# Moving one of four weight-quarter sums of a Strassen-like block from GpSimd to VectorE

### What is the reference?

```python
def squared_relu_mlp(h, w_up, w_down):
    return jnp.square(jax.nn.relu(h @ w_up)) @ w_down
...
for i in range(DEPTH):            # DEPTH = 2
    ...
    h = rms_norm(x, ffn_pre_g[i])
    x = x + rms_norm(squared_relu_mlp(h, w_up[i], w_down[i]), ffn_post_g[i])
```

### What does the change do?

The in-place difference w11 - w21 leaves GpSimd's list of sums, which has three operations a block now. VectorE makes it with the same operands, in front of the rest of T1, after a wait for GpSimd's three sums (s1 reads the old w21). ScalarE's head of T3 waits for VectorE's difference on a semaphore of its own.

```diff
-SUMS, FIRSTS, JOINS = 4, 2, 4
-SUM_OF = {P_T2: 2, P_T1: 1, P_T3: 4, P_A22: 3}
+SUMS, FIRSTS, JOINS = 3, 2, 4
+SUM_OF = {P_T2: 2, P_T1: 1, P_A22: 3}
...
+        mixed_difference = sem("mixed_difference")
...
                     nc.gpsimd.tensor_tensor(s4_sb, w12, s2_sb, ALU.subtract).then_inc(mixed_sum, 1)
-                    nc.gpsimd.tensor_tensor(w21, w11, w21, ALU.subtract).then_inc(mixed_sum, 1)
...
                 if i in SUM_OF:
                     act.wait_ge(mixed_sum, of_block(b, SUMS, SUM_OF[i], ii))
+                elif i == P_T3:
+                    act.wait_ge(mixed_difference, of_block(b, 1, 1, ii))
...
             def mixed_rest(b, i, ii=0):
 
+                if i == P_T1:
+                    upper = quarters(2 * (b % 2))
+                    dve.wait_ge(mixed_sum, of_block(b, SUMS, SUMS, ii))
+                    nc.vector.tensor_tensor(upper[:, :, P:2 * P], upper[:, :, 0:P], upper[:, :, P:2 * P],
+                                            ALU.subtract).then_inc(mixed_difference, 1)
                 dve.wait_ge(mixed_hi, of_block(b, PRODUCTS, i + 1, ii))
```

### Where does the old version spend its time?

One profiled execution on the slowest core, in us unless ns is written; L12 is line 12 of the kernel. 1 busy time (PEld: TensorE's weight loads), 2 busy tenths in 40 slices (PEclk: granted clock), 3 DMA queues, 4 the chain that ended last, 5 costly groups with the idle time before them and its releaser, 6 DMA issues. The chain is left out here.

```text
span 1901.1 us, 28143 instructions
## 1 busy us (share of the span) xinstructions
PE 1854.4 (98%) x10762; PEld 1585.8 (83%) x10762; DVE 1160.8 (61%) x1647; ACT 816.3 (43%) x1433; POOL 382.8 (20%) x303
## 2 busy tenths in 40 slices
PE   9999999999999999999999999999999999999997
PEld 7785578889889888897889788897888898989897
DVE  6957956643787556766652356625474368847474
ACT  5216855434546253542123521225553355535362
POOL 0330006500022314103320033300200000522221
PEclk9999999999999999999999999999999999999999
DMA  4330014402233232322332022320351223232231
GB/s 166 121 100 23 1 49 146 150 12 89 79 93 108 89 110 81 119 74 83 98 105 75 31 92 89 99 68 34 134 177 56 67 68 111 78 111 93 95 109 48
DMA packets 99059, 167.73 MB, mean 88 GB/s; under 512 B 5632, under 2 KB 32384, under 8 KB 98688
## 3 DMA queue, kind: packets, MB, share of 16 engines
q1 hardware_dynamic: 98944, 166.15, 27.1%
HBM read 164.03 MB, written 2.10 MB: 87 GB/s over the span
## 5 line engine op out<-in xcount | busy, mean ns | idle before, releaser
L1245 DVE TENSOR_TENSOR w_lo<-raw,w_hi 128x1024 fp32r<-128x1024 f32 x256 | 332.6, 1322 | 255.9 <-ACT w_hi L738 254.4
L738 ACT ACTIVATE w_hi<-raw 128x1024 fp32r<-128x1024 f32 x256 | 264.6, 1057 | 355.4 <-PE ps L1919 344.1
L1919 PE MATMUL ps<-act_hi,w_lo 128*128 128x512 f32 x860 | 340.8, 396 | 6.9 <-DVE w_lo L1245 4.3
L1919 PE MATMUL ps<-act_lo,w_hi 128*128 128x512 f32 x864 | 336.4, 390 | 0.0
L1919 PE MATMUL ps<-act_hi,w_hi 128*128 128x512 f32 x860 | 335.6, 390 | 0.0
L1919 PEld LDWEIGHTS ps<-act_hi,w_lo 128*128 128x128 f32 x860 | 161.9, 188 | 45.2 <-DVE w_lo L1245 6.4
L1919 PEld LDWEIGHTS ps<-act_lo,w_hi 128*128 128x128 f32 x864 | 162.7, 188 | 35.0 <-issue 1.9
L1919 PEld LDWEIGHTS ps<-act_hi,w_hi 128*128 128x128 f32 x860 | 161.7, 188 | 34.1
L1919 PE MATMUL ps<-ff_lo,w_hi 128*128 128x512 f32 x448 | 177.0, 395 | 0.0
L1919 PE MATMUL ps<-ff_hi,w_hi 128*128 128x512 f32 x448 | 177.0, 395 | 0.0
L1919 PE MATMUL ps<-ff_hi,w_lo 128*128 128x512 f32 x448 | 177.0, 395 | 0.0
(11 more groups left out here) (252 smaller groups left out, 4030.2 us busy)
## 6 DMA issues: line engine op xcount, KB each, us to landing
raw<-in_db_w_qkv SPq DMA_DIRECT2D x72, 512.0 KB, 3.8
raw<-in_w_up SPq DMA_DIRECT2D x64, 512.0 KB, 3.7
raw<-in_w_down SPq DMA_DIRECT2D x64, 512.0 KB, 3.6
raw<-in_xa_wkv SPq DMA_DIRECT2D x32, 512.0 KB, 3.7
raw<-in_da_w_qkv SPq DMA_DIRECT2D x24, 512.0 KB, 3.9
raw<-in_xa_wq SPq DMA_DIRECT2D x16, 512.0 KB, 3.7
raw<-in_xa_wo SPq DMA_DIRECT2D x16, 512.0 KB, 3.7
raw<-in_da_w_o SPq DMA_DIRECT2D x8, 512.0 KB, 3.8
```

The source lines that it names most:

```text
L738: nc.scalar.activation(w_hi[:, g % 4], raw[:, g % 4], ACT.Copy).then_inc(w_hi_ready, 1)
L1245: nc.vector.tensor_tensor(w_lo[:, g % 4], raw[:, g % 4], w_hi[:, g % 4].bitcast(f32), ALU.subtract).then_inc(w_lo_ready, 1)
L1919: last = nc.tensor.matmul(ps[:, s + m, 0:width], left, right, start=(k == 0 and n == 0 and not early), stop=(k == KT - 1 and n == 2))
```

### What were the times without the change?

| what | value |
|---|---|
| median of 3 runs | 1905.82 us (1903.93 to 1906.89) |
| profiled execution | 1902.94 us, its span 1901.1 us |
| granted TensorE clock | 0.997 |
| PE busy | 1854.4 us, 98% |
| DVE (VectorE) busy | 1160.8 us, 61% |
| ACT (ScalarE) busy | 816.3 us, 43% |
| POOL (GpSimd) busy | 382.8 us, 20% |

### What was expected?

TensorE was taken to bound the kernel, waiting 10.2 us for the third join in six pieces. Six times 0.5 us, about 3 us, was to come off, giving 1902.8 us, range 1899.3 to 1905.8 us.

### Did it help?

The kernel needs nearly the same time, 0.28% less.

| | before | changed |
|---|---|---|
| median | 1905.57 us (6 runs, 1903.93 to 1908.12) | 1900.32 us (6 runs, 1899.05 to 1903.09) |
| ratio | | 0.9972, 95% interval 0.9959 to 0.9985 |
| profiled execution, its span | 1902.94 us, 1901.1 us | 1899.56 us, 1897.8 us |

The change made the kernel 0.28% faster. By its interval the gain is 2.9 to 7.8 us; between the two profiled executions it is 3.4 us.

What follows compares the result with a forecast made beforehand.

Steps and rivals of the forecast that it cites:

- The bottleneck and the mechanism: TensorE's matmuls run back to back except for 10.2 us waiting for the third join, late through VectorE's GpSimd-caused backlog.
- What GpSimd's fourth sum cost: At six late third joins: the removed GpSimd operation held up one rest alone, 1.19 against 0.68 us, 0.5 us each.
- What the difference costs on VectorE: About 0.6 us per block, behind the third join where 0.68 us were idle; pushes almost nothing into GpSimd's stretch.
- The sum: Over the six waits for the third join: 6 times 0.5 us, about 3 us out of 10.2 us.
- The way to the other side: Difference meets GpSimd's operations, both pushed 1.1 us; six waits grow 0.6 us each, others appear; near 1910 us, chance 0.08.

### Why the prediction held its range, and which of its terms were wrong

**The main cause of the gain.** GpSimd has one sum fewer, and its sums hold up VectorE. A VectorE operation whose two inputs lie in SBUF is slowed when it meets one of them: on 128 x 512 elements it ends 0.55 us after the end of the sum and takes up to 1.83 us, against 0.68 us alone. Four such sums in a block left VectorE so far behind that, in six of the 24 blocks, the third of its joins of products in PSUM came late, and TensorE waited 10.2 us for it in all. With three sums, as changed, it waited 6.8 us; with two, the third left out and a quarter of the weights used in its place, not at all. With a GpSimd operation that nothing needs put behind the three sums, the rest of the change kept, it waited 10.3 us again, and the kernel took 1.0003 (0.9994 to 1.0012) times the time before, against 0.9972 (0.9959 to 0.9985) for the change alone.

**The bottleneck and the mechanism** were right: TensorE runs without a gap in this stage except for its wait for VectorE's third join; VectorE is late through GpSimd; and what is won at these waits stays won. The profiled executions differ by 3.4 us, which is the fall of the waits.

**What GpSimd's fourth sum cost** was put at 0.5 us in each of six places, 3 us. That term was mis-sized: with the difference w11 - w21 left out on both engines the waits fell to 4.7 us, so it cost 5.5 us, 0.9 us a place. I had read the 0.5 us from one place, where a join that reads PSUM passed beside the sum, and multiplied it by six. In the third place the fourth sum held up a whole rest (the subtraction that makes the low part of a weight; 1.78 us against 0.68 us), and the wait there fell from 2.1 to 0.5 us. Over the six places the fourth sum itself held up VectorE by 3.6 us. The other 1.8 us came by a way that the prediction did not have: with nobody making the difference, GpSimd starts the next block's sums sooner after the third join, 0.34 us against 0.80 us in the third place, while VectorE is still idle, and the first rest behind that join is held up for less long.

**What the difference costs on VectorE** was said to be almost nothing, as 0.68 us stood idle behind the join. That step was wrong too: 2.1 us, 0.35 us a place, the part of the 5.5 us that the change gave back. By place it cost 0.2, 0.4, 0.7, 0, 0.2 and 0.6 us. The idle time, in which VectorE waited for a high part from ScalarE, held most of the difference. But without it GpSimd's first sum ran partly in that idle time. With it VectorE's operations are held up by GpSimd's sums for 1.7 us more over the six places. In the third place the first rest behind the join took 1.83 us behind the difference, 1.60 us in the kernel before and 1.13 us without it. These 2.1 us are read from one profiled execution of each kernel: the ratios with and without the difference on VectorE, 0.9972 (0.9959 to 0.9985) and 0.9966 (0.9955 to 0.9976), do not tell the two apart.

**The sum**, about 3 us, came out near the 3.4 us of the traces by luck, as the two errors nearly cancelled: 5.5 - 2.1 against 3.0 - 0. They are mostly one effect: the 1.8 us that GpSimd's earlier start gave when nobody made the difference are what the difference on VectorE took away again (1.7 us), and the prediction had neither. The likeliest time, 1902.8 us, is above the median of 1900.32 us, which is inside the range. I had thought a change within 0.2% likelier than a gain above it; the measured ratio is a gain of 0.28%, and its interval begins at 0.15%.

**The way to the other side**, the difference itself meeting GpSimd's sums and new waits appearing, did not come: it met sums only in blocks whose delay TensorE did not feel (there it took 1.78 us at 638 us), and the waits stayed six. With the difference put ahead of the second and third joins instead, TensorE waited 8.4 us, which is 3.7 us more than with no difference, 0.62 us a place; the kernel took 0.9985 (0.9975 to 0.9995) times the time before. So by the traces the place behind the join is what kept its price at 0.35 us.

**What the runs leave open.** The median fell by 5.25 us, the waits by 3.4 us. The 3.4 us lie inside the measurement's interval (2.9 to 7.8 us), and single executions also differ by where a few matmuls run at the lower clock, 1.4 to 1.6 us at a time. In 25 executions of the kernel before, the span went from 1899.3 us at a mean granted clock of 0.998 to 1908.0 us at 0.994. No run was made to find more in it. Why each of the six places pays another amount was read from timelines and not tried by itself. Why GpSimd starts at another distance from the join in each kernel stays open; the trace shows only that its first sum waits there for the load of the weights.

### What carries over to other kernels?

Where GpSimd and VectorE both work on tensors in SBUF, ask of a GpSimd operation which VectorE operations it holds up, though GpSimd itself is mostly idle: here one of 1.7 us cost TensorE 0.9 us in each place where it waited, and the same work on VectorE (0.6 us) cost it 0.35 us. Put what VectorE takes over behind the result that the bottleneck waits for (0.35 us a place), not ahead of it (0.62 us). And do not size such a term by one place: 0.5 us multiplied by six was off by almost half. Even what the fourth sum held up in all six places, 3.6 us, is short of the 5.5 us, as the sums that stay began sooner, too; only the run without the operation gave its price.

### What did the hardware show?

- The end of the held-up operation is sharp. From 560 to 780 us, of all VectorE's operations on 128 x 512 elements in SBUF alone that took over 0.9 us, 27 in the kernel before and 23 in the changed one, every one ended 0.55 us after the end of a GpSimd sum; alone they take 0.68 us. The joins of 128 x 512 elements that read PSUM kept their 0.67 to 0.69 us beside a GpSimd sum, seven times in the kernel before. The Trainium skill's page "SBUF — State Buffer", section "Who interferes with whom", says that a VectorE instruction with two SBUF inputs contends with a GpSimd instruction that reads SBUF, and that one with at most one SBUF input, outside VectorE's two-port modes, does not; the traces agree with both halves, with the durations just given.
- It works both ways. In the same stretch of both kernels GpSimd's sums took 1.28 to 1.32 us when no VectorE operation on SBUF was under way as they started. Beside one of 128 x 512 elements they mostly took 1.62 to 1.75 us, and beside one of 128 x 1024 elements 2.17 to 2.28 us. That operation took 2.31 to 2.33 us against 1.22 us alone.
- TensorE's granted clock was 0.50 (the level of 1.2 GHz) for about 3 us at a different place in each of two executions, 96 us in one and 955 us in the other, with TensorE busy without a gap up to it; it cost 1.6 us in the one and 1.4 us in the other.
